# Output gates spread over four slots, their second slab in the float tiles, and adaLN weights loaded in the branch slots of the first group

## The chip, the cores and the metric

One Trainium2 chip, all eight cores, the same program on each core with its own part of the batch: one prompt of 2048 tokens and 16 sample sequences of 8 tokens. The cores exchange nothing. The metric is the device time of the slowest core in microseconds (us).

## The reference, cut to what matters

Two layers of a decoder trunk. Each layer has a mixer with two parallel branches (RG-LRU and GLA), sigmoid merge gates, an output projection, and a ConvFFN; both halves take shift, scale and gate from a conditioning vector (adaLN).

```python
mod = (silu(c) @ p['ada_w'] + p['ada_b'])[:, None, :]          # 6 x 1024 columns
sh1, sc1, g1, sh2, sc2, g2 = split(mod, 6)
h = rmsnorm(x, norm_mix_g) * (1 + sc1) + sh1
xl, gl, q, k, v, og, lr, mga, mgb = split(h @ p['w_in'])
xc = causal_conv(xl)                                            # branch A: conv + RG-LRU
hl = rg_lru(xc);  yA = hl * gelu(gl)
o = gla(q, k, v, log_alpha(lr))                                 # branch B: chunked state S
yB = rmsnorm(o, gla_norm_g) * silu(og)                          # og: the output gates
merged = sigmoid(mga) * (yA @ w_branch_a) + sigmoid(mgb) * (yB @ w_branch_b)
x = x + g1 * (merged @ w_out)
h = rmsnorm(x, norm_ffn_g) * (1 + sc2) + sh2
x = x + g2 * ((silu(causal_conv(ug)) * uv) @ ffn_w_down)        # ug, uv = halves of h @ ffn_w_up
```

## The kernel before, in words

**Stages.** The sequence is cut into three groups of columns that pass one after the other: groups 0 and 1 have 768 prompt tokens each, group 2 has 512 prompt tokens and the 128 sample tokens. For each group `g` and layer `l` five stages follow one another: branches, merge, out, up, down. A group is worked in two blocks `b` of 384 columns. Features stand on the partitions. TensorE (PE) works each stage's projections as eight matmuls of 128x128 by 384 (`proj`, L471).

**Slots.** The branches run in eight slots `u` (`pe_branches`, `act_branches`, `dve_branches`, `pool_branches`). Slot `u` holds one third-quarter `u // 2` of the LRU channels and block `u % 2`. On PE a slot is: gate branch `gl` (three projections), state tile work `tb` and transposes `tn`, the LRU gate matmuls (`pe_gates`, L1141), the next slot's `xl` (three projections), the next tile's `ta`, and then what fills the slot: `v` and heads in slots 0 and 1, the sixteen output gate projections `og` in slots 2 and 3 (eight each), and the first two merge gates `G` (four projections each) in slots 5 and 6 (`GATES`, L313). ACT follows each slot with gelu, tanh, exp, sqrt, and then Silu for `og` (L892) or tanh for `G` (L1513). DVE has the conv taps, the scans (L1263 to L1292), the state update `S` (L958), the norm of o (L1008) and yB (L1026). In slot 7 PE has only the LRU gates; the last transposes `tn` come behind it. A slot is counted below from its first LRU gate matmul to the next slot's.

**Weights.** Every load is issued from POOL's queue in program order and casts f32 to bf16. Five slab buffers of 1 MB (bf16) are called A to E, in an order that turns with the stage; `place_slabs` says by hand which weight follows which in a buffer, and a load waits on POOL (L556) until PE is through with the buffer's last user. Slab `og1` has buffer D behind `gl0`; `gl2` has A behind `og0`; `mg01` (the weights of merge gates 0 and 1) has D behind `og1`. Three buffers of 512 KB in `R2` (`scgs`, where q and k lie during the branches) hold merge gate weights 2 to 7 and the adaLN blocks. POOL also casts the conv's output (`pool_xcb`, L1206), on which the LRU gates wait, and the state (`pool_Sb`, L968).

**adaLN.** A layer's adaLN weights are 24 blocks `h` of 512 KB. A block is sixteen matmuls of 17 columns (`pe_mod`, L586), one DVE addition (`dve_mod`, L592), and for blocks 8 to 11 one more operation (L597). Eight blocks run at the start. `MODS` puts the others into the stages of group 0: twelve in the merge of layer 0, twelve in its up and down, sixteen in the merge of layer 1. In a merge two of them stand behind the merge gates of each of the eight chunks `m`, and POOL issues their loads between those of the merge gate weights (L1577) and of the branch slabs `ab`.

**Merge.** For each chunk and block, PE does A (twelve matmuls on yA, L1532) and B (eight on yB, L471), in the order (0,0), (1,0), (0,1), (1,1), (2,0) and so on; behind (m,1) come the gates of chunk m+2 (32 matmuls on weights in `R2`). `pool_merge` issues for each m the gate weights m+2 and then slab `ab(m+5)`, which waits for the buffer of `ab(m)`.

**Float tiles.** `GF` is one array of eight float tiles of 128x384. The heads of slot 0 use them, the last of them until DVE's `kd` of block 1, head 3; then nothing until the merge gates.

**PSUM banks.** A ring hands out banks in turn by the count of its takes: ring G has banks 5 to 7, ring L 3 and 4, ring `all` 0 to 7. The merge, the up stage, the first eight adaLN blocks and those of the merges and of the up stage take from `all`; other takes of a stage from it come to a multiple of eight. During `out` the sums of squares of the next norm lie in banks 6 and 7 (block 0 and block 1) until DVE has scaled that block (L681; in group 2 L692).

Of the kernel before, what the change touches and what calls it, by code (L numbers as in the profile page):

```python
# [13 lines left out]
D = 1024  # L14
# [147 lines left out]
def program(book):  # L162
# [37 lines left out]
    with ExitStack() as ctx:  # L200
# [28 lines left out]
        KD = [[R2[:, (4 + h) * n:(5 + h) * n] for h in range(4)] for n in GN]  # L229
        scg_t = [R2[:, i * 2048:(i + 1) * 2048] for i in range(3)]  # L230
# [57 lines left out]
        landed = [sig("landed%d" % i, 16) for i in range(5)]  # L288
        landed_mg = [sig("landed_mg%d" % i, 16) for i in range(3)]
# [23 lines left out]
        GATES = [{5: [0], 6: [1]}] * 2 + [{8: [0, 1]}]  # L313

        SH = {3: [0], 4: [1], 5: [2], 6: [3]}

# [26 lines left out]
        scgs = Ring([(scg_t[i], landed_mg[i]) for i in range(3)])  # L343
        gfs = Ring(gf_t)
# [18 lines left out]
        def place_slabs(l, g):  # L363
# [30 lines left out]
            for mo in range(8):  # L394
# [3 lines left out]
        MODS = {("mrg", 0, 0): [(0, h) for h in range(8, 20)],  # L398
                ("ffn", 0, 0): [(0, h) for h in range(20, 24)] + [(1, h) for h in range(0, 8)],
                ("mrg", 1, 0): [(1, h) for h in range(8, 24)]}  # L400

        def mods_at(name, l, g, i, n):
            hs = MODS.get((name, l, g), [])
            per = -(-len(hs) // n)
            return hs[i * per:(i + 1) * per]

        def place(l, g):
# [24 lines left out]
            for u in range(8):  # L432
                for ci in range(3):
# [6 lines left out]
                    if BLOCKS[g][u % 2][3]:  # L440
                        xps.give((l, g, u, ci), lru_dve, l, g, "conv", u, ci)
            for m in range(8):
# [5 lines left out]
                for (lm, h) in mods_at("mrg", l, g, m, 8):  # L448
                    scgs.give(("mod", lm, h), mod_pe, lm, h)
# [24 lines left out]
        def slab(name, l, g):  # L474
            t, land = slabs.of(name, l, g)
# [83 lines left out]
        def pool_mod_first(e):  # L559
            for i in range(4):  # L560
                t, land = slabs.of("mod", 0, i)
                e.dma_start(out=t[:, 0:2048], in_=dada[0, 2 * i]).then_inc(*land.up("mod", 0, i, 0))
                e.dma_start(out=t[:, 2048:4096], in_=dada[0, 2 * i + 1]).then_inc(*land.up("mod", 0, i))

        def pool_mod(e, l, h):
            t, land = scgs.of("mod", l, h)
            wait_if(e, scgs.before("mod", l, h))
            e.dma_start(out=t, in_=dada[l, h]).then_inc(*land.up("mod", l, h))

        def pe_mod(e, l, h, name="all"):  # L570
            if (l, h) == (0, 0):
                e.wait_ge(*set_act.at("sc"))
            if l == 0 and h < 8:
                t, land = slabs.of("mod", 0, h // 2)
                e.wait_ge(*land.at("mod", 0, h // 2))
                wv = slab_k(t[:, 2048 * (h % 2):2048 * (h % 2) + 2048], 8, 256)
            else:
                t, land = scgs.of("mod", l, h)
                e.wait_ge(*land.at("mod", l, h))
                wv = slab_k(t, 8, 256)  # L580
            ps, was = banks.take(name, ("mod", l, h), mod_dve, l, h)
# [1560 lines left out]
```

## Time and profile before

| what | us |
|---|---|
| median of three runs | 3562.87 |
| the three runs | 3508.10, 3562.87, 3584.67 |
| the profiled execution | 3509.59 |
| its span on the slowest core (core 5) | 3508.0 |
| spans of the other cores | 3463.5 to 3486.9 |
| PE busy (matmul), share of the span | 2919.0, 83% |
| DVE busy | 1945.7, 55% |
| ACT busy | 1618.5, 46% |

The profile is one execution on core 5. A busy share is a mean over stages that have different limits. "Idle before <-X" is the time in which an engine stood still ahead of an instruction, and X is what ended it. PEclk is the share of TensorE's full clock that was granted in a stretch.

### The profile page before, as it was taken

What the parts mean: (1) busy time and instruction counts of PE and PEld (TensorE: products, weight loads), DVE (VectorE), ACT (ScalarE), POOL (GpSimd) and SP (SyncE); (2) the same over time, 40 slices, a digit from 0 to 9 for tenths busy, and PEclk for the clock granted to TensorE, in tenths of its full rate; (3) what the DMA queues carried; (4) which work ended last, traced back from release to release, by engine and by line L of the source; (5) the groups of instructions that cost most, each with busy time, mean ns of one, the idle gap of its engine ahead of it and who ended that gap; (6) DMA issues with size and microseconds to landing.
All of it is one profiled execution on the core that took longest, in us unless ns stands there. A gap on an engine that the chain in (4) does not pass through costs nothing.

```text
span 3508.0 us, 58448 instructions; the slowest of 8 cores (3463.5 to 3508.0 us)
## 1 busy us (share of the span) xinstructions
PE 2919.0 (83%) x17960; PEld 1682.5 (48%) x17960; DVE 1945.7 (55%) x4126; ACT 1618.5 (46%) x3231; POOL 464.8 (13%) x762
## 2 busy tenths in 40 slices
PE   4986999987789987699988789988667898766988
PEld 2443556444455544355544355554335565423666
DVE  3566264467346466636456735555663655675374
ACT  3665153576234466515256624436442444634252
POOL 2121101012100012100002200001220000131000
PEclk9879999999999999999999899998768999967999
DMA  8425968451976552355544165454447464545654
GB/s 151 72 48 105 149 117 146 92 95 29 177 155 98 93 116 48 89 104 96 102 87 91 29 137 120 87 117 92 117 126 150 89 115 99 107 131 152 120 97 93
DMA packets 115230, 371.51 MB, mean 106 GB/s; under 512 B 12048, under 2 KB 59376, under 8 KB 100336
## 3 DMA queue, kind: packets, MB, share of 16 engines
q0 software_dynamic: 51456, 284.88, 46.9%
q1 hardware_dynamic: 63472, 82.90, 7.5%
q8 instruction: 154, 2.52, 0.3%
q14 instruction: 148, 1.21, 0.1%
HBM read 615.33 MB, written 37.25 MB: 186 GB/s over the span
## 4 chain that ended last, share of the span: by engine, by line
PE 60%; DMA 11%; DVE 10%; ACT 9%; issue 8%; POOL 1%; DVEq 0%; ACTq 0%; SPq 0%; POOLq 0%
PE ps L471 36%; PE ps L1787 9%; DMA R<-w_mg 5%; PE ps L870 3%; PE ps L1532 3%; PE ps L1619 3%; PE ps L1141 2%; DMA slab<-w_qv 2%; DMA o_gl<-GF 1%; ACT xT L1230 1%; ACT xT L1242 1%; DMA R<-ada_t 1%; DVE R L1285 1%; DVE R L1189 1%; DVE GF L681 1%
## 5 line engine op out<-in xcount | busy, mean ns | idle before, releaser
L471 PE MATMUL ps<-hT,slab 128*128 128x384 bf16 (+5 forms) x8448 | 1427.6, 330 | 155.9 <-ACT U L892 32.7
L471 PEld LDWEIGHTS ps<-hT,slab 128*128 128x128 bf16 x8448 | 835.0, 100 | 726.3 <-issue 254.2
L1738 DVE SCALAR_TENSOR_TENSOR GF<-ps,vecs,GF 128x384 f32<-128x384 f32 (+1 forms) x528 | 302.2, 573 | 223.9 <-ACT GF L1706 154.8
L1787 PE MATMUL ps<-U,slab 128*128 128x384 bf16 (+1 forms) x2112 | 336.8, 319 | 7.2 <-DVE GF L1738 3.7
L1706 ACT ACTIVATE GF<-ps,vecs 128x384 f32<-128x384 f32 (+1 forms) x264 | 172.4, 653 | 347.5 <-PE ps L471 346.5
L1189 DVE SCALAR_TENSOR_TENSOR R<-ps,vecs,R 128x384 f32<-128x384 f32 (+1 forms) x432 | 247.5, 573 | 47.6 <-DVE R L1193 1.4
L661 ACT ACTIVATE xb<-xT 128x384 bf16<-128x384 f32 (+1 forms) x192 | 96.4, 504 | 374.8 <-DVE xT L1595 313.4
L1787 PEld LDWEIGHTS ps<-U,slab 128*128 128x128 bf16 x2112 | 206.7, 98 | 127.4 <-issue 12.5
L1560 DVE SCALAR_TENSOR_TENSOR GF<-GF,ps 128x384 f32<-128x384 f32 (+1 forms) x192 | 101.9, 532 | 297.3 <-PE ps L1532 229.1
L1513 ACT ACTIVATE GF<-ps 128x384 f32<-128x384 f32 (+1 forms) x192 | 87.2, 475 | 374.2 <-PE ps L471 325.1
L1595 DVE SCALAR_TENSOR_TENSOR xT<-ps,modT,xT 128x384 f32<-128x384 f32 (+1 forms) x192 | 109.7, 572 | 269.7 <-PE ps L1787 224.7
L471 PE MATMUL ps<-hT,R 128*128 128x384 bf16 (+1 forms) x1152 | 196.9, 331 | 44.7 <-DMA R<-w_mg 44.7
L1141 PE MATMUL ps<-xb,slab 128*128 128x384 bf16 (+1 forms) x672 | 166.1, 358 | 53.6 <-ACT xT L1218 24.2
L1532 PE MATMUL ps<-U,slab 128*128 128x384 bf16 (+1 forms) x1152 | 205.9, 331 | 3.8 <-DVE U L1292 2.6
L1230 ACT ACTIVATE xT<-ps,der 128x384 f32<-128x384 f32 (+1 forms) x288 | 157.9, 563 | 57.9 <-PE ps L1141 40.4
L471 PEld LDWEIGHTS ps<-hT,R 128*128 128x128 bf16 x1152 | 115.2, 101 | 124.2 <-issue 62.3
L471 PE MATMUL ps<-U,slab 128*128 128x384 bf16 (+1 forms) x768 | 139.0, 326 | 27.1 <-DVE U L1026 27.1
L1206 POOL CAST xb<-R 128x384 bf16<-128x384 f32 (+1 forms) x144 | 83.5, 587 | 527.5 <-DVE R L1189 448.7
L1532 PEld LDWEIGHTS ps<-U,slab 128*128 128x128 bf16 x1152 | 116.2, 102 | 74.3 <-issue 15.4
L1285 DVE TENSOR_TENSOR_SCAN R<-xT,HS 128x384 f32<-128x384 f32 (+1 forms) x144 | 137.1, 952 | 19.3 <-DVE xT L1265 16.6
L870 PE MATMUL ps<-slab,hT 128*128 128x512 bf16 x544 | 132.8, 403 | 16.7 <-DMA slab<-w_qv 12.0
L968 POOL TENSOR_SCALAR Sbf<-S,Dt 128x256 bf16<-128x256 f32 x128 | 126.0, 998 | 128.6 <-PE ps L946 106.7
(192 smaller groups left out, 3501.7 us busy)
## 6 DMA issues: line engine op xcount, KB each, us to landing
slab<-w_up POOLq DMA_DIRECT2D x66, 1024.0 KB, 9.0
slab<-w_qv POOLq DMA_DIRECT2D x36, 1024.0 KB, 11.3
slab<-w_dn POOLq DMA_DIRECT2D x48, 704.0 KB, 7.4
slab<-w_ab POOLq DMA_DIRECT2D x48, 640.0 KB, 8.1
slab<-w_xl POOLq DMA_DIRECT2D x24, 992.0 KB, 9.3
slab<-w_gl POOLq DMA_DIRECT2D x24, 992.0 KB, 13.2
R<-ada_t POOLq DMA_DIRECT2D x40, 512.0 KB, 11.2
R<-w_mg POOLq DMA_DIRECT2D x36, 512.0 KB, 9.7
```

The source lines that it names most:

```text
L471: mm = e.matmul(out[:, :w], lhsT=wv[:, k, col0:col0 + 128], rhs=src[:, k, c0:c0 + w], start=k == 0, stop=k == kc - 1)
L870: mm = e.matmul(ps, lhsT=hT[:, k, 3 + t * 128:3 + (t + 1) * 128], rhs=wv[:, k, :], start=k == 0, stop=k == 7)
L968: e.tensor_scalar(out=Sbf[l][:, h, :], in0=S32[l][:, h, :], scalar1=Dt[:, h, t:t + 1], scalar2=None, op0=MUL).then_inc(*gla_pool.up(l, g, ...
L1141: mm = e.matmul(ps[:, :w], lhsT=wv[:, pi, :], rhs=xbs.of("xcb", l, g, u, k)[:, :w], start=ii == 0, stop=ii == len(prs) - 1)
L1189: op = e.scalar_tensor_tensor(out=xc[:, :pw], in0=ps[:, j:j + pw], scalar=wj, in1=xc[:, :pw], op0=MUL, op1=ADD)
L1230: e.activation(out=ring.of(l, g, u, ci)[:, :w], in_=banks.of(name, l, g, u, ci)[:, :w], func=AF.Tanh, scale=0.5, bias=dr[:, col + c:col + ...
L1285: e.tensor_tensor_scan(out=xc[:, :pw], data0=T[:, :pw], data1=M[:, :pw], initial=HS[l][:, c:c + 1], op0=MUL, op1=ADD).then_inc(*lru_dve.up ...
L1532: mm = e.matmul(PA[:, :w], lhsT=wv[:, k, :], rhs=yAT[g][:, k, c0:c0 + w], start=k == 0, stop=k == 11)
L1595: op = e.scalar_tensor_tensor(out=xs, in0=ps[:, :pw], scalar=modT[l][:, gate_off + mo, 0:1], in1=xs, op0=MUL, op1=ADD)
L1706: e.activation(out=cv[:, :w], in_=ps[:, 2:2 + w], func=AF.Identity, scale=vec[l][:, V_FCW + 44 + f:V_FCW + 45 + f], bias=vec[l][:, V_FCB + ...
L1738: op = e.scalar_tensor_tensor(out=cv[:, :pw], in0=ps[:, j:j + pw], scalar=wj, in1=cv[:, :pw], op0=MUL, op1=ADD)
L1787: mm = e.matmul(ps[:, :w], lhsT=wv[:, k, :], rhs=actT[g][:, k, c0:c0 + w], start=k == 0, stop=k == 21)
```

## The change

The sixteen output gate projections of groups 0 and 1 go into slots 2 to 5, four each: chunks 0 to 3 of block 0, chunks 4 to 7 of block 0, and the same of block 1. Behind the third of them PE takes the next slot's first `gl` projection, and then the fourth. The merge gates 0 and 1 move from slots 5 and 6 to slots 6 and 7. Slab `og1` goes to the float tiles 0 to 5, loaded once `kd` of block 1, head 3 is done, on which POOL now waits. `gl2` moves to buffer D, `mg01` to A behind `og0` and its load from slot 3 to slot 4; `ab1` and `ab2` change buffers, so that `ab2`, issued in slot 7, waits for merge gate 1 of slot 7. In group 0 thirteen adaLN blocks of each layer are loaded and used in slots 1 to 5 (1, 5, 1, 5, 1): one buffer for them in `GF` (`modgs`), and pairs in slab buffers (D and B in slot 2, C and E in slot 4). Their matmuls stand behind the third output gate, in a bank of ring L; DVE adds them behind the next conv. In group 0 `xl2` is therefore issued in slot 2, and `xl3` and `gl3` in slot 4. The merges hold no adaLN block any more; fourteen stand in up and down of layer 0. Group 2 keeps its order.

```diff
+        og1_t, modg_t = GF[:, 0:4096], GF[:, 4096:6144]
-        GATES = [{5: [0], 6: [1]}] * 2 + [{8: [0, 1]}]
+        GATES = [{6: [0], 7: [1]}] * 2 + [{8: [0, 1]}]
+        def og_items(g, u):
+            if smp(g):
+                return [(4 * (u - 2) + cc, b) for cc in range(4) for b in range(2)] if u in (2, 3) else []
+            return [(4 * (u % 2) + cc, u // 2 - 1) for cc in range(4)] if 1 < u < 6 else []
+        def mods_br(l, g, u):
+            if g or u > 5:
+                return []
+            places = ["", "g", "gDDBB", "g", "gCCEE", "g"]
+            h = (8, 10)[l] + sum(len(s) for s in places[:u])
+            return [(h + i, x) for i, x in enumerate(places[u])]
...
-        MODS = {("mrg", 0, 0): [(0, h) for h in range(8, 20)],
-                ("ffn", 0, 0): [(0, h) for h in range(20, 24)] + [(1, h) for h in range(0, 8)],
-                ("mrg", 1, 0): [(1, h) for h in range(8, 24)]}
+        MODS = {("ffn", 0, 0): [(0, h) for h in range(21, 24)] + [(1, h) for h in range(0, 10)] + [(1, 23)]}
```

In the slot loops of `pe_branches` and `dve_branches`:

```diff
-                pe_gl(e, l, g, u)
+                pe_gl(e, l, g, u, range(1 if og_items(g, u - 1)[3:] and not smp(g) else 0, 3))
...
-                elif u < 4:
-                    pe_og(e, l, g, u - 2)
+                pe_og(e, l, g, og_items(g, u)[:3])
+                if mods_br(l, g, u):
+                    pe_mods(e, l, [h for h, _ in mods_br(l, g, u)], "L")
+                if og_items(g, u) and not smp(g):
+                    pe_gl(e, l, g, u + 1, [0])
+                pe_og(e, l, g, og_items(g, u)[3:])
                 for m in GATES[g].get(u, []):
                     pe_G(e, l, g, m, "G")
...
                 if u < 7:
                     dve_conv(e, l, g, u + 1)
+                for h, _ in mods_br(l, g, u):
+                    dve_mod(e, l, h)
```

In `pool_branches`:

```diff
             put("gl1")
+            if not smp(g):
+                e.wait_ge(*gla_dve.at(l, g, "kd", 1, 3))
+            mods(1, "g")
...
                     put("og0")
-                    put("og1")
-                elif u == 3:
+                    if smp(g):
+                        put("og1")
+                    else:
+                        e.dma_start(out=og1_t, in_=dwqv[l, 5]).then_inc(*landed_og.up(l, g))
+                elif u == 3 and g > 0:
                     put("xl3")
                     put("gl3")
...
                 if u < 7:
                     pool_xcb(e, l, g, u + 1)
-                if u == 1:
+                mods(u + 1, "BCDE")
+                mods(u + 1, "g")
+                if u == (1 if g else 2):
                     put("xl2")
-                elif u == 2:
+                if u == 2:
                     put("gl2")
-                elif u == 3:
+                if u == 4 and g == 0:
+                    put("xl3")
+                    put("gl3")
+                if u == (3 if smp(g) else 4):
                     t, land = slabs.of("mg01", l, g)
```

## Rows read from the trace of the kernel before

**Rows 1.** Windows of slots 2 and 6 (group 1, layer 0), slot 6 (layer 1): stretch, length, busy us.
```profile
1310.40:1342.37 31.97, 25.50 (x147) 13.66 (x147) 19.58 (x36) 21.38 (x41) 6.37 (x9) 0.95 0.17 27
1425.20:1449.49 24.29, 19.01 (x126) 10.56 (x123) 20.24 (x37) 18.41 (x36) 5.90 (x8) 1.00 0.01 2
1980.86:2008.06 27.20, 21.92 (x126) 11.56 (x124) 20.18 (x37) 18.41 (x36) 5.91 (x8) 0.87 0.01 1
```

**Rows 2.** Timeline of PE, slot 2 of group 1, layer 0: start, us, work, idle before.
```profile
1327.53 10.81 PE L471 MATMUL ps<-hT,slab 128*128 128x384 bf16 x56 [2.99 <-ACT U L892]
1339.05 1.47 PE L471 MATMUL ps<-hT,slab 128*128 128x384 bf16 x8 [0.70 <-ACT xT L1218]
```

**Rows 3.** Timeline of ACT, same slot.
```profile
1325.60 1.28 ACT L892 ACT_TABLE_LOAD   x1
```

**Rows 4.** Timeline of PE, end of slot 4 of group 1, layer 0.
```profile
1398.92 0.37 PE L941 MATMUL ps<-U,atm 128*128 128x256 bf16 x1 [2.62 <-DVE S L958]
```

**Rows 5.** Windows of slots 2 to 6, both layers: sum of group 0, of group 1.
```profile
sum 284.70, PE 226.99 PEld 119.83 DVE 204.18 ACT 195.35 POOL 67.43; mean PE 113.49 PEld 59.91 DVE 102.09 ACT 97.67 POOL 33.72
...
sum 282.70, PE 219.67 PEld 116.79 DVE 201.49 ACT 194.92 POOL 68.34; mean PE 109.83 PEld 58.39 DVE 100.74 ACT 97.46 POOL 34.17
```

**Rows 6.** Windows from slot 7 to `out`: PE, PEld, DVE, ACT, POOL, PEclk, DMA share, GB/s.
```profile
306.65:434.33 127.68, 101.47 (x737) 59.41 (x735) 47.16 (x101) 25.55 (x48) 17.28 (x32) 0.91 0.92 160
872.39:1005.96 133.57, 103.07 (x802) 61.20 (x799) 49.29 (x107) 25.55 (x48) 19.39 (x36) 0.91 0.93 163
1449.49:1565.74 116.25, 94.80 (x545) 54.34 (x543) 43.83 (x81) 25.56 (x48) 10.96 (x20) 0.90 0.60 123
2008.06:2118.01 109.95, 93.02 (x545) 53.53 (x543) 43.81 (x81) 25.56 (x48) 11.27 (x22) 0.92 0.65 130
```

**Rows 7.** Timeline of PE, merge of group 0, layer 0.
```profile
339.21 0.96 PE L586 MATMUL ps<-scT,R 128*128 128x17 bf16 x32
...
351.26 6.92 PE L471 MATMUL ps<-hT,R 128*128 128x384 bf16 x32 [7.82 <-DMA R<-w_mg]
```

**Rows 8.** Timeline of PE, group 1: slot 7 and first B (layer 0), first merge gates (layer 1).
```profile
1459.69 1.87 PE L1018 MATMUL ps<-identb,ONB 128*128 128x128 bf16 x16 [5.90 <-DVE ONB L1008]
...
1474.07 2.72 PE L471 MATMUL ps<-U,slab 128*128 128x384 bf16 x8 [9.43 <-DVE U L1026]
...
2042.47 5.40 PE L471 MATMUL ps<-hT,R 128*128 128x384 bf16 x32
```

**Rows 9.** Timeline of ACT, the square roots of slot 7, group 1, layer 0.
```profile
1462.87 1.35 ACT L1252 ACTIVATE xT<-xT 128x384 f32<-128x384 f32 x3
```

**Rows 10.** Timeline of POOL, slot 7 and merge of group 1, layer 0.
```profile
1455.38 0.55 POOL L1577 DMA_DIRECT2D R<-w_mg  x1
1484.19 0.53 POOL L556 DMA_DIRECT2D slab<-w_ab  x1 [28.27 <-PE ps L471]
```

**Rows 11.** DMA: traffic of 702 to 730 us; issue to landing, 1451 to 1456 us.
```profile
DMA packets 574, 4.23 MB, mean 151 GB/s; under 512 B 55, under 2 KB 55, under 8 KB 189
...
R<-w_mg POOLq DMA_DIRECT2D x1, 512.0 KB, 10.7
```

**Rows 12.** Line 592, DVE's adaLN addition: ns min/median/max.
```profile
L592 DVE TENSOR_TENSOR modT<-ps,vecs x48: 182/194/195, 31.5 to 1005.5; 128x34 f32<-128x34 f32 x48
```

**Rows 13.** Timeline of PE, start of up: group 1 layer 0, group 2 layer 0.
```profile
1597.29 3.05 PE L471 MATMUL ps<-hT,slab 128*128 128x386 bf16 x9 [2.54 <-DVE GF L681]
...
2769.05 3.16 PE L471 MATMUL ps<-hT,slab 128*128 128x258 bf16 x14 [8.07 <-DVE GF L692]
```

**Rows 14.** Windows, group 0: slots 0 and 1 of both layers; slot 0 on core 3.
```profile
97.34:160.63 63.29, 59.02 (x269) 27.12 (x268) 29.24 (x58) 42.05 (x72) 7.74 (x13) 0.81 0.59 98
678.46:733.71 55.25, 49.39 (x270) 24.48 (x268) 30.28 (x59) 41.68 (x72) 7.74 (x13) 1.00 0.62 105
...
97.30:131.20 33.90, 29.50 (x159) 14.29 (x158) 17.04 (x34) 27.02 (x47) 4.77 (x8) 1.00 0.46 71
```

**Rows 15.** Waits of POOL: us in total, times, longest.
```profile
POOL R L568 <- PE ps L586: 120.8, 14, 15.9
```

More of the change, by code:

```diff
@@ L441, in place @@
                         xps.give((l, g, u, ci), lru_dve, l, g, "conv", u, ci)
+            if not smp(g):
+                for i in range(6 if g else 8):
+                    gfs.free[i] = (gla_pe, (l, g, "og", 7, 1))
             for m in range(8):
@@ L474, in slab @@
         def slab(name, l, g):
+            if name == "og1" and not smp(g):
+                return og1_t, landed_og.at(l, g)
             t, land = slabs.of(name, l, g)
@@ L559, in pool_mod_first @@
         def pool_mod_first(e):
[L560 to L563, printed above, removed]
+            for h in range(8):
+                pool_mod(e, 0, h)
         def pool_mod(e, l, h):
-            t, land = scgs.of("mod", l, h)
-            wait_if(e, scgs.before("mod", l, h))
@@ L568, in pool_mod, with pe_mods @@
-            e.dma_start(out=t, in_=dada[l, h]).then_inc(*land.up("mod", l, h))
+            ring, key, half = mod_at[(l, h)]
+            t, land = ring.of(*key)
+            if half == 0:
+                wait_if(e, ring.before(*key))
+            e.dma_start(out=t[:, 2048 * half:2048 * half + 2048], in_=dada[l, h]).then_inc(*land.up("mod", l, h))
         def pe_mod(e, l, h, name="all"):
-            if (l, h) == (0, 0):
+            pe_mods(e, l, [h], name)
+        def pe_mods(e, l, hs, name):
+            if hs[0] == 0 and l == 0:
@@ L583, in pe_mod @@
-            pv = ps[:, 0:34].rearrange("p (m s) -> p m s", s=17)
-            for mi in range(2):
-                for k in range(8):
-                    mm = e.matmul(pv[:, mi, :], lhsT=wv[:, k, mi * 128:(mi + 1) * 128], rhs=scT[:, k, :], start=k == 0, stop=k == 7)
-            mm.then_inc(*mod_pe.up(l, h))
+            ps, was = banks.take(name, ("mods", l, hs[0]), mod_dve, l, hs[-1])
+            wait_if(e, was)
+            for i, h in enumerate(hs):
+                ring, key, half = mod_at[(l, h)]
+                t, land = ring.of(*key)
+                e.wait_ge(*land.at("mod", l, key[2] if ring is not slabs else key[2] + 1))
+                wv = slab_k(t[:, 2048 * half:2048 * half + 2048], 8, 256)
+                pv = ps[:, 34 * i:34 * i + 34].rearrange("p (m s) -> p m s", s=17)
+                mod_in[(l, h)] = pv, hs[-1]
+                for mi in range(2):
+                    for k in range(8):
+                        mm = e.matmul(pv[:, mi, :], lhsT=wv[:, k, mi * 128:(mi + 1) * 128], rhs=scT[:, k, :], start=k == 0, stop=k == 7)
+                mm.then_inc(*mod_pe.up(l, h))
@@ L1147, in pe_gl @@
             t, landed_ = slab("gl%d" % g3, l, g)
-            if b == 0:
+            if b == 0 and 0 in chunks:
                 e.wait_ge(*landed_)
-            for ci in range(3):
+            for ci in chunks:
                 ps, was = banks.take("L", ("gl", l, g, u, ci), lru_act, l, g, "ge", u, ci)
```

101 lines of the change are left out of this document (53 added, 48 removed).

## The prediction, made before the changed kernel was run

> **What bounds the kernel now.** I read the windows slot by slot first, then PE's timeline inside a slot, then the merges, and last POOL's queue and the clock.
>
> A slot takes either about 32 us or about 24. Slot 2, with eight output gate projections, has 32.0 us, of which PE works 25.5; slot 6, with four merge gate projections, has 24.3, with PE at 19.0 and DVE at 20.2 [rows 1]. So the slot with fewer projections is not short of PE. At its end PE waits 2.62 us for DVE's state update, which stands behind a scan [rows 4]: about 24.3 us is the floor that DVE's chain sets. Above it a slot pays for PE. In slot 2 PE has a hole of 2.99 us in the middle: three gates fill the three banks of ring G, and the fourth has to wait until ACT is through its square roots and has loaded the Silu table [rows 2, 3]. Behind the gates it waits another 0.70 us for gelu [rows 2].
>
> From slot 7 to `out` the four stages of groups 0 and 1 take 127.7, 133.6, 116.3 and 110.0 us. The two of group 0 run the DMA engines at a share of 0.92 and 0.93, those of group 1 at 0.60 and 0.65 [rows 6]. In group 0 the weights of a merge gate came 7.82 us late, while two adaLN blocks took PE only 0.96 us [rows 7]: there the adaLN blocks cost as traffic, not as matmuls. The rest of such a stretch is slot 7, where PE does nothing for 5.90 us and then, after one A, for another 9.43 us [rows 8].
>
> **Output gates.** No projection is added; four move from slot 2 to 4 and four from slot 3 to 5, the merge gates from 5 and 6 to 6 and 7. All of slots 2 to 6 then carry four. At full clock four projections ran in 24.3 us, at a granted clock of 0.87 in 27.2 [rows 1]. The `gl` projection put ahead of the fourth gate falls into the 2.99 us hole (8 matmuls at 5.40/32 = 0.169 us are 1.35 us [rows 8]), and its bank was freed by a tanh long before. New is one Silu load of 1.28 us [rows 3] and the way back to gelu in slots 4 and 5. In slot 4 ACT has the time, since DVE's conv and scan end the slot [rows 4]; without that cover four stages with two such slots would cost 8 x 1.28 = 10 us. I take 25.2 us for a slot, nearer to the floor, because the one row at 27.2 is the one at the lower clock. Twenty slots: 20 x 25.2 = 504.0 against 284.70 + 282.70 = 567.40 [rows 5]: **-63.4**. Bounds: 486 (24.3 each, -81) and 544 (27.2 each, -23).
>
> **adaLN blocks in group 0.** Thirteen a layer, at 0.48 us of PE each [rows 7] and 0.194 us of DVE [rows 12]. In slots 2 and 4 the 2.4 us of PE for five blocks lie in the same hole, but DVE is the floor and takes 5 x 0.194 = 1.0 us and as much again for the waits between and the halvings of blocks 8 to 11: 2 us a slot; slots 1, 3, 5 at 0.5. That is 5.5 us a layer, **+11**. POOL issues fourteen more loads in the branches per layer, at 0.55 us each [rows 10], between casts and state updates that wait for DVE or PE: nothing, unless such a load has to wait for a buffer (rival c).
>
> Their landing: PE wants the five blocks of slot 2 about 14.6 us into it. In layer 1 the queue moved 151 GB/s over 702 to 730 us [rows 11]; with six blocks of 0.52 MB more and `xl2` of 1.0 MB moved out of the way, 2.1 MB or 14 us more stand in it, and I put the last block 4 us late there, **+4** (bounds 0 and 8). In layer 0 the slots are longer. That length is this core's low clock, 63.3 against 55.3 us in slots 0 and 1 for the same work [rows 14], and I leave 8 us of it in layer 0's slots 2 to 6: **+8** (0 and 8). `xl2` and `xl3`, now issued behind the blocks, have some 10 us until PE wants them; a late one stops PE.
>
> On the landing a rule speaks otherwise. In the Trainium skill, "DMA: Bandwidth & Descriptors", section "Anatomy of one DMA", a load from GpSimd takes 2.0 us plus its bytes at 436 GB/s. By that a block of 512 KB lands in 3.2 us (an estimate), no block is late, and the sum is 4 us lower, 3408. The trace disagrees: 10.7 us for such a load, behind others [rows 11].
>
> **Slot 7 and the merge.** PE gets the four projections of merge gate 1 into its idle time. Count from slot 7's start (1449.49 in group 1, layer 0). Three run from +10.2, when the norm of o frees a bank [rows 8], to +14.3. The fourth waits until ACT, whose roots end at +14.7 [rows 9], has loaded a table and read the first: +16.5; it ends at +17.9. The transposes (1.87) end at +19.8. Before, they ended at +12.1, but PE stood until +24.6 then for a bank that held transposed values, at B of (0,0) [rows 8]. From `all` 8 + 12 + 9 = 29 takes had come by then, which starts a merge at bank 5; now it is 8 + 11 = 19, bank 3, and two As and a B go ahead of the first held bank. Three pairs A, B (60 x 0.169 = 10.1) end at +29.9; then come the gates of chunk 2. Their weights are the new lateness: their load stands on POOL behind `ab2`, which now waits for +17.9 instead of going at +1.9, so it is issued at +19.6 instead of +5.9 [rows 10], and lands, three `ab` loads ahead of it, some 10.7 to 13 us later [rows 11]: +32.8. Next on POOL is `ab5`, which waits for the end of the third pair as it did (28.27 us [rows 10]), so the weights of chunk 3 come as before. From the gates of chunk 2 to `out` a merge without adaLN took 2118.0 - 2042.5 = 75.5 us [rows 6, 8]. Together 108.3; I take 110 for a share of lower clock (0.90 to 0.92 in all four [rows 6]). All four alike: 440 against 487.45 [rows 6]: **-47.5**. Bounds: 106 (weights in time, -63) and 118 (a weight as late as the 7.82 us once seen [rows 7], -15).
>
> **Up.** At bank 5 PE runs two projections and then waits for bank 7, where a sum of squares still lies: 2.54 us in three stages and about 8 in two of group 2, one row each [rows 13]. At bank 3 it has four projections ahead of it. That fills the 2.5 us three times and gives about 1.8 us twice (16 matmuls of 258 columns at 0.169 x 258/384): **-11** (0 and -12.5). Two more adaLN blocks in up and down of layer 0: **+1**.
>
> **The sum.** -63.4 + 11 + 4 + 8 - 47.5 - 11 + 1 = -97.9. The profiled execution took 3509.59, of it 1.6 us outside the span: **3411.7, say 3412**. It is the low end of the three runs (3508.1 to 3584.67); their median lies 1.5% above it. A median as far above would be 3464.
>
> **Rivals.**
> (a) The freed slots stay at 27.2 us, as slot 6 of group 1, layer 1 [rows 1]: 40 us less gain, 3452. For it: low clock came in slots with four projections. Against it: the holes shrink.
> (b) The merges stay fed late, 118 us each: 3444. For it: POOL's queue is in order and `ab2` now holds it. Against it: the DMA share of 0.6.
> (c) Slower: the adaLN loads hold POOL. Each waits for PE to have used its buffer, and behind it wait the casts and the weights `xl2`, `gl2`, `xl3`, `gl3`, then PE. Such waits came to 120.8 us in 14, 15.9 the longest [rows 15]. Ten slots with 15.9 each are +159, 3571; from 9.8 us each all the gain is gone. Against it: in a slot the blocks are used before the next cast is due.
> (d) Slower by the clock. On this core the same slots cost 63.3 us at a granted 0.81 and 55.3 at 1.00 (2.4 GHz), a factor of 1.146; core 3 had 1.00 for the first [rows 14]. If PE, less idle now, were held at 0.81 in all four branch and merge stretches (527 + 440 us) that costs 141 us: 3553; held in the other stages too, it goes past 3580. The Trainium skill, "TensorE: Matmul & The Clock Gate", section "The HAM clock gate", says that a die goes to 13/16 of the clock once three of its cores run dense matmuls; on this trace core 3's die did not, and up ran at 1.00 where PE is never idle.
> (e) The change doesn't do what it says: slots 2 and 3 give up what 4, 5 and 7 take, and the adaLN blocks cost in the branches what they free: about 3500.
>
> **How the numbers follow.** Forecast 0.54, (a) 0.16, (b) 0.13, (c) 0.05, (d) 0.05, (e) 0.07. The line for faster by over 2%, about what a measurement of this kernel tells from no change, is 3439. The forecast's own range, 3370 to 3450, lies below it for most: 0.46 of 0.54; (a) and (b) are near it and give 0.10. Faster 0.56, slower 0.05 from (c) and (d), within 2% the rest, 0.39. All bounds at their best give 3365, at their worst 3495. The range of 3365 to 3490 holds the forecast, (a), (b) and a median that lies 1.5% high, and leaves out (c), (d) and (e).
>
> **What would show it.** Slots 2 to 6 at 24 to 26 us with a hole under 2 us ahead of the fourth gate; in group 0 slots 2 and 4 some 2 to 6 us longer. Slot 7 to `out` near 110 us in all four stages, with the DMA share near 0.6, and a short wait for the weights of chunk 2. Up's first wait gone in group 0 layer 1 and group 1. It is wrong if PE waits for adaLN blocks, `xl2` or `xl3` in group 0, if slots 4 and 5 grow past 27, or if a granted clock of 0.81 spreads.

## The result, and the profile of the changed kernel

The changed kernel took 3457.5, 3457.8 and 3460.9 us; its ratio to the kernel before is 0.985, 95% interval 0.982 to 0.988. The forecast was 3412 us. (The comparison sets aside executions in which the cores of one die ran at a lower clock than those of the other; so 3508.1 and 3514.2 us stand for the kernel before in it, not the median of 3562.87, and all times below are read in the same way.) The span of the profiled execution fell from 3508.0 to 3456.0 us: -52, where the sum had said -98. The time lies inside the range, but one of the forecast gains did not come.

Two gains of the three came. First, slots 2 to 6, windows of the changed kernel (core 0): stretch, length, busy us of PE, PEld, DVE, ACT and POOL, PEclk, DMA share, GB/s. The first two lines are both layers of group 0, the next two of group 1.

```profile
150.82:285.96 135.14, 107.65 (x797) 59.23 (x796) 104.62 (x209) 97.83 (x188) 37.43 (x52) 0.94 0.60 96
721.34:856.14 134.80, 106.88 (x795) 59.24 (x793) 104.23 (x206) 98.02 (x187) 37.26 (x52) 0.94 0.51 96
...
1282.41:1407.62 125.21, 98.16 (x604) 53.05 (x604) 100.67 (x184) 97.54 (x188) 33.98 (x44) 0.97 0.24 45
1832.79:1958.60 125.81, 99.25 (x604) 53.23 (x603) 100.78 (x185) 97.79 (x188) 34.05 (x44) 0.96 0.24 45
```

Together 520.96 against 567.40 [rows 5], -46.4; the sum had -63.4 + 11 + 4 + 8 = -40.4. The up stage gave more than forecast (below). The missing gain is in the third part. From slot 7 to `out`, the same four stretches as [rows 6]:

```profile
286.00:419.90 133.90, 100.32 (x578) 56.70 (x576) 43.69 (x83) 27.52 (x54) 10.95 (x20) 0.86 0.56 107
856.10:984.00 127.90, 99.07 (x579) 56.40 (x577) 43.62 (x83) 27.65 (x54) 11.02 (x20) 0.88 0.54 112
1407.62:1538.92 131.30, 99.77 (x577) 56.34 (x575) 44.16 (x83) 27.48 (x52) 10.94 (x20) 0.88 0.54 110
1958.60:2087.40 128.80, 99.22 (x578) 56.26 (x576) 43.42 (x81) 27.38 (x52) 11.35 (x22) 0.88 0.55 111
sum 521.90, PE 398.38 PEld 225.68 DVE 174.88 ACT 110.03 POOL 44.25; mean PE 99.60 PEld 56.42 DVE 43.72 ACT 27.51 POOL 11.06
```

521.9 us where the prediction had 440 and the kernel before 487.45 [rows 6]: these four stages became 34 us longer, not 47 shorter. All four are alike, as forecast, but at 130 and not at 110. PE works about 99 us in each and stands still for 29 to 34. The DMA engines are less busy (0.54 to 0.56) than before in any of the four [rows 6]. In the list of PE's waits over the whole span the weights of the merge gates lead (us in total, times, longest); the first line is the changed kernel, the second the kernel before.

```profile
PE ps L508 <- DMA R<-w_mg: 101.0, 18, 13.5
...
PE ps L471 <- DMA R<-w_mg: 44.7, 20, 7.8
```

Where it falls, in PE's timeline of the merge of group 1, layer 0 (start, us, work, idle before): the gates of chunk 2 and of chunk 4.

```profile
1450.05 7.22 PE L508 MATMUL ps<-hT,R 128*128 128x384 bf16 x32 [13.26 <-DMA R<-w_mg]
...
1481.09 7.06 PE L508 MATMUL ps<-hT,R 128*128 128x384 bf16 x32 [8.84 <-DMA R<-w_mg]
```

And POOL's timeline of the same stretch:

```profile
1427.99 1.66 POOL L595 DMA_DIRECT2D slab<-w_ab  x3 [18.46 <-issue]
1429.62 0.56 POOL L1635 DMA_DIRECT2D R<-w_mg  x1
1437.33 0.53 POOL L595 DMA_DIRECT2D slab<-w_ab  x1 [7.15 <-PE ps L508]
1437.85 0.54 POOL L1635 DMA_DIRECT2D R<-w_mg  x1
1472.79 0.53 POOL L595 DMA_DIRECT2D slab<-w_ab  x1 [34.41 <-PE ps L508]
1473.31 0.54 POOL L1635 DMA_DIRECT2D R<-w_mg  x1
```

There are two waits of POOL, not one. The first: `ab2`, `ab3`, `ab4` and behind them the weights of chunk 2 (L1635, 1429.62) go 22.0 us into slot 7, since `ab2` has to wait for merge gate 1 (the profile names no releaser for this wait, it says "issue"; that it is the buffer is read from `place_slabs`, and the first experiment tests it); those weights land 20.2 us later, at 1449.81. The second: `ab6` waits 34.41 us, and behind it stand the weights of chunk 4, issued at 1473.31, 1.1 us after PE was ready for them. The prediction had the first, too small, and not the second.

My theory is that the order of issues on POOL made the loss, at these two places. The rival is that it was bytes: that the merge is bound by what the DMA engines bring at some 110 GB/s, and that mending the order only makes another slab late.

### The profile page after: what moved, and what is told of

The parts are those of the page before. It is cut to its first block, busy times and chain, and to the rows that moved or that the text cites. A ratio compares the mean times of both kernels' runs of the same rounds, so it can differ in the third digit from the quotient of the medians.

```text
span 3456.0 us, 58413 instructions; the slowest of 8 cores (3422.6 to 3456.0 us)
## 1 busy us (share of the span) xinstructions
PE 2866.5 (83%) x17942; PEld 1661.4 (48%) x17960; DVE 1941.1 (56%) x4126; ACT 1624.2 (47%) x3239; POOL 462.4 (13%) x762
## 4 chain that ended last, share of the span: by engine, by line
PE 60%; DMA 11%; DVE 10%; ACT 8%; issue 8%; POOL 1%; DVEq 0%; ACTq 0%; SPq 0%; POOLq 0%
PE ps L508 36%; PE ps L1843 9%; DMA R<-w_mg 6%; PE ps L1596 4%; PE ps L914 3%; PE ps L1675 3%; DVE R L1232 2%; PE ps L1184 2%; DMA o_gl<-GF 2%; ACT xT L1273 1%; DMA GF<-sg_s 1%; PE ps L699 1%; DVE R L1227 1%; DMA slab<-ada_t 1%; DVE R L1328 1%
## 5 line engine op out<-in xcount | busy, mean ns | idle before, releaser
L508 PE MATMUL ps<-hT,slab 128*128 128x384 bf16 (+4 forms) x8192 | 1366.1, 326 | 156.9 <-ACT xT L1261 27.9
L508 PEld LDWEIGHTS ps<-hT,slab 128*128 128x128 bf16 x8192 | 801.7, 99 | 698.7 <-issue 254.9
L1843 PE MATMUL ps<-U,slab 128*128 128x384 bf16 (+1 forms) x2112 | 337.2, 319 | 1.3 <-DVE GF L1794 0.8
L508 PE MATMUL ps<-hT,R 128*128 128x384 bf16 (+1 forms) x1152 | 201.9, 337 | 101.3 <-DMA R<-w_mg 101.0
L1232 DVE SCALAR_TENSOR_TENSOR R<-ps,vecs,R 128x384 f32<-128x384 f32 (+1 forms) x432 | 247.4, 573 | 47.5 <-DVE R L1236 1.4
L1184 PE MATMUL ps<-xb,slab 128*128 128x384 bf16 (+1 forms) x672 | 158.3, 341 | 57.3 <-ACT xT L1261 26.2
L508 PEld LDWEIGHTS ps<-hT,R 128*128 128x128 bf16 x1152 | 116.2, 102 | 184.5 <-issue 127.3
L1596 PE MATMUL ps<-U,slab 128*128 128x384 bf16 (+1 forms) x1152 | 195.4, 320 | 0.0
L1778 ACT ACTIVATE GF<-GF 128x384 f32<-128x384 f32 (+1 forms) x264 | 131.3, 497 | 14.0 <-DVE GF L1794 9.2
L1811 DVE TENSOR_TENSOR U<-GF,ps 128x384 bf16<-128x384 f32 (+1 forms) x264 | 137.0, 522 | 0.1
## 6 DMA issues: line engine op xcount, KB each, us to landing
slab<-w_gl POOLq DMA_DIRECT2D x24, 992.0 KB, 12.8
```

The source lines that it names most:

```text
L508: mm = e.matmul(out[:, :w], lhsT=wv[:, k, col0:col0 + 128], rhs=src[:, k, c0:c0 + w], start=k == 0, stop=k == kc - 1)
L1184: mm = e.matmul(ps[:, :w], lhsT=wv[:, pi, :], rhs=xbs.of("xcb", l, g, u, k)[:, :w], start=ii == 0, stop=ii == len(prs) - 1)
L1232: op = e.scalar_tensor_tensor(out=xc[:, :pw], in0=ps[:, j:j + pw], scalar=wj, in1=xc[:, :pw], op0=MUL, op1=ADD)
L1596: mm = e.matmul(PA[:, :w], lhsT=wv[:, k, :], rhs=yAT[g][:, k, c0:c0 + w], start=k == 0, stop=k == 11)
L1778: e.activation(out=cv[:, :w], in_=cv[:, :w], func=AF.Silu).then_inc(*ffn_act.up(l, g, "silu", f, b))
L1811: e.tensor_tensor(out=actT[g][:, f, c0:c0 + w], in0=gfs.of("cv", l, g, f, b)[:, :w], in1=banks.of("uv", l, g, f, b)[:, :w], op=MUL).then_i ...
```

## The experiments

In the runs beside the experiments the kernel before took 3479 to 3523 us, median 3489; each ratio is to those on the same chip. The changed kernel's 3459 us, with which the times below are compared, come from the first comparison, on another chip; on a chip of the experiments it took 3461 (below).

**`ab2` behind the weights of chunk 2.** The slab is issued behind the first merge gate load, no longer ahead of it.

```diff
                 elif u == 7:
-                    if not smp(g):
-                        put("ab2")
                     put("ab3")
...
                     e.dma_start(out=t, in_=dwmg[l, m + 2]).then_inc(*land.up("mg", l, g, m + 2))
+                if m == 0 and not smp(g):
+                    pool_slab(e, "ab2", l, g, dwab[l, 2], 2560)
```

> One edit to the changed kernel: slab ab2 of the merge is issued on POOL behind mg2 and no longer ahead of it. In the changed kernel mg2 is issued 22.0 us into the last slot of g1 l0 and lands 20.2 us later, and the gates of chunk 2 wait 13.26 us for it. Theory M (the order of issues on POOL: ab2 waits for the gates of chunk 1, and ab3, ab4 and mg2 stand behind it): mg2 is issued before 12 us into the slot, its wait falls below 3 us in each of the four merges, and the time by 4 x 10 to 12, to 3411 to 3420; the waits for mg4 (8.8) stay. Rival B (the merge is bound by what the DMA engines bring, 107 to 112 GB/s in this stretch): mg2 lands earlier but another slab later, the stretch from slot 7 to the projection keeps its 128 to 134 us, and the time stays within 10 us of 3459.

Measured: 3443.1 us (two runs), ratio 0.986 (0.978 to 0.994). That is 16 us less than the changed kernel, not 40 to 48. The windows sum and PE's waits in the merge of group 1, layer 0 (core 3):

```profile
sum 501.90, PE 401.39 PEld 226.81 DVE 174.74 ACT 110.10 POOL 44.19; mean PE 100.35 PEld 56.70 DVE 43.68 ACT 27.53 POOL 11.05
```

```profile
1427.47 5.40 PE L508 MATMUL ps<-hT,R 128*128 128x384 bf16 x32
...
1440.73 6.78 PE L508 MATMUL ps<-hT,R 128*128 128x384 bf16 x32 [4.61 <-DMA R<-w_mg]
...
1463.01 7.57 PE L508 MATMUL ps<-hT,R 128*128 128x384 bf16 x32 [9.01 <-DMA R<-w_mg]
```

The weights of chunk 2 are now issued 7.7 us into slot 7, and their wait is gone, as theory M had it (first line, no idle time). But PE now comes sooner to chunk 3, and the weights of that come no sooner: they stand behind `ab5`, which goes when PE is through with a slab. So 4.61 us come back there, and chunk 4 still waits 9.01. Of a wait removed only a part was gained. Theory M did not have that, and on this run alone rival B was not excluded.

**`ab6` behind `ab1`.** The other place: `ab6` and `ab7` change buffers, and with them the first two slabs of the up stage.

```diff
-put(("BADECBAD" if smp(g) else "BDAECBAD")[m], "ab%d" % m, ...)
+put(("BADECBAD" if smp(g) else "BDAECBDA")[m], "ab%d" % m, ...)
-put("BADECBADECB"[j], "up%d" % j, ...)
+put(("BADECBADECB" if smp(g) else "BDAECBADECB")[j], "up%d" % j, ...)
```

> One edit to the changed kernel: ab6 takes buffer D behind ab1, and ab7 buffer A behind ab2 (the two change places, and the first two slabs of the up projection with them), so that ab6 waits for the first half of chunk 1 and no longer of chunk 2, and mg4, behind it on POOL, too. Theory M: the wait of the gates of chunk 4 for mg4 (8.84 us in g1 l0) falls below 2 us in four merges, and the time by 4 x 7 to 9, to 3424 to 3431; the wait of 11 to 13 us at chunk 2 stays. Rival B (bytes, not order): ab7 or mg5 comes late instead, the stretch stays at 128 to 134 us, and the time within 10 us of 3459.

Measured: 3417.7 us, ratio 0.978 (0.972 to 0.984): 41 us less than the changed kernel, somewhat more than expected. The four stages took 479.6 us, 42 less. The same two places, chunks 2 and 4 of group 1, layer 0 (core 7):

```profile
1433.06 8.30 PE L508 MATMUL ps<-hT,R 128*128 128x384 bf16 x32 [14.14 <-DMA R<-w_mg]
...
1456.18 5.40 PE L508 MATMUL ps<-hT,R 128*128 128x384 bf16 x32
```

Chunk 4 doesn't wait any more, chunk 2 does as before. Nothing came late in its place: rival B falls for this place. The buffer of `ab6` cost more than the wait that the prediction had seen coming.

**Both.**

> Both edits of the two runs before. Theory M: the two waits add, the stretch from slot 7 to the projection comes to 106 to 114 us in each group and layer (127.8 to 133.9 in the changed kernel), and the time to 3370 to 3390. Rival B: once the slabs come sooner the DMA engines are the bound at some 110 GB/s, the gain of the two is less than that of the better one plus 10 us, and the time is above 3400.

Measured: 3396.4 us, ratio 0.972 (0.967 to 0.977). Slot 7 to `out` (core 5):

```profile
290.00:403.10 113.10, 97.60 (x579) 56.17 (x577) 43.67 (x83) 27.72 (x54) 10.96 (x20) 0.94 0.65 125
840.30:951.40 111.10, 96.68 (x579) 55.79 (x577) 43.59 (x83) 27.65 (x54) 10.94 (x20) 0.95 0.64 129
1375.60:1488.50 112.90, 97.57 (x578) 55.89 (x575) 44.11 (x83) 27.43 (x52) 10.95 (x20) 0.95 0.66 129
1905.20:2019.20 114.00, 98.44 (x579) 56.23 (x577) 43.42 (x81) 27.41 (x52) 11.29 (x22) 0.94 0.64 126
```

The four stages are at the 110 us of the prediction, within 4; the time is 16 us below the forecast. The gain is 63 us against the changed kernel, about the sum of the two (16 + 41), and the DMA engines bring the same bytes at 125 to 129 GB/s instead of 107 to 112. It is somewhat less than theory M said (3370 to 3390); what was seen in the first run is still there, a wait at chunk 3 (all waits for `w_mg` come to 48.0 us over the whole span):

```profile
1418.56 6.90 PE L508 MATMUL ps<-hT,R 128*128 128x384 bf16 x32 [5.27 <-DMA R<-w_mg]
```

**Both, and every merge gate load one step earlier.** The three buffers allow it: the load of chunk 3 goes ahead of `ab5`, that of chunk 4 ahead of `ab6`, and so on.

```diff
+            if not smp(g):
+                mg(2)
+                pool_slab(e, "ab2", l, g, dwab[l, 2], 2560)
             for m in range(8):
-                if m < 6:
-                    t, land = scgs.of("mg", l, g, m + 2)
...
+                i = m + 2 if smp(g) else m + 3
+                if i < 8:
+                    mg(i)
```

> Both edits, and each w_mg load of the merge one step earlier on POOL (mg3 ahead of ab5, mg4 ahead of ab6, and so on; three buffers hold them). With both edits the gates of chunk 3 still wait 5.27 us and those of chunk 6 2.07 us in g1 l0 for w_mg issued 12 us before. Theory M (issue time decides): these waits go in four merges, 111 to 114 us become 104 to 108, and the time falls by 15 to 30 us, to 3365 to 3380. Rival B (at 125 to 129 GB/s the DMA engines are now the bound): a slab of ab2 to ab5 comes late instead, and the time stays within 8 us of 3395.

Measured: 3357.4 and 3356.6 us, ratio 0.962 (0.958 to 0.966): 39 us less again, more than expected, and the fastest of all versions here. The windows and the wait (core 3):

```profile
287.30:389.70 102.40, 94.56 (x578) 55.33 (x575) 43.70 (x83) 27.55 (x54) 10.91 (x20) 0.97 0.74 137
826.70:929.10 102.40, 94.50 (x577) 55.21 (x575) 43.59 (x83) 27.61 (x54) 10.90 (x20) 0.97 0.76 139
1352.00:1455.70 103.70, 95.14 (x578) 55.22 (x575) 44.15 (x83) 27.41 (x52) 10.95 (x20) 0.97 0.76 139
1876.30:1978.60 102.30, 95.42 (x578) 55.52 (x575) 43.39 (x81) 27.50 (x52) 11.25 (x22) 0.97 0.73 140
sum 410.80, PE 379.61 PEld 221.28 DVE 174.83 ACT 110.07 POOL 44.02; mean PE 94.90 PEld 55.32 DVE 43.71 ACT 27.52 POOL 11.00
```

```profile
PE ps L508 <- DMA R<-w_mg: 13.6, 6, 3.4
```

521.9 us have become 410.8, the wait 101.0 has become 13.6, and the traffic rises to 137 to 140 GB/s. Rival B is out: the bytes are the same, and the DMA engines bring them sooner once POOL issues them sooner. The time fell by 102 us against the changed kernel, the four stages by 111.

**The output gates alone.** The adaLN blocks go back to the merges and to the up stage of group 0, with the `MODS` of before; POOL's order there is that of group 1.

```diff
-            if g or u > 5:
+            if g >= 0:
                 return []
...
-        MODS = {("ffn", 0, 0): ...}
+        MODS = {("mrg", 0, 0): [(0, h) for h in range(8, 20)],
+                ("ffn", 0, 0): [(0, h) for h in range(20, 24)] + [(1, h) for h in range(0, 8)],
+                ("mrg", 1, 0): [(1, h) for h in range(8, 24)]}
```

> The output gates in four slots of four alone: the adaLN blocks of the first group go back into its merges and its up projections, as in the kernel before, and POOL's order in the first group is that of the second. Theory: the adaLN move is nearly neutral. Slots 2 to 6 of the first group fall from 135 to 125 us in each layer (-20), its merges grow by 12 and 16 blocks of 0.96 us, of which some lie in the waits for mg2 and mg4 (+5 to +28): 3440 to 3467. Rival: the adaLN move is what gained the 52 us, since it empties the merges: 3485 to 3500.

Measured: 3512 to 3530 us, ratio 1.009 (1.006 to 1.013): slower than the kernel before, and slower than both expectations. Slot 7 to `out` (core 0):

```profile
276.70:434.10 157.40, 110.74 (x771) 63.25 (x768) 47.21 (x101) 27.57 (x54) 17.31 (x32) 0.85 0.75 131
856.20:1018.00 161.80, 114.74 (x835) 65.71 (x832) 49.24 (x107) 27.64 (x54) 19.45 (x36) 0.86 0.76 134
1447.60:1578.40 130.80, 102.46 (x577) 57.31 (x575) 43.81 (x81) 27.38 (x52) 10.95 (x20) 0.88 0.55 109
2000.60:2129.50 128.90, 100.63 (x577) 56.74 (x575) 43.77 (x81) 27.38 (x52) 11.27 (x22) 0.89 0.54 111
```

These four take 578.9 us, 91 more than before [rows 6]. The slots, 497.3 us in all, had gained 70 [rows 5]. So the spreading of the output gates by itself is a loss of 32 to 39 us with this order of the `ab` slabs.

**The output gates alone, with both edits on POOL.**

> The output gates in four slots of four alone (the adaLN blocks stay in the merges and up projections of the first group, as in the kernel before), with mg2 ahead of ab2 and with ab6 behind ab1 on POOL. It tells what the adaLN move is worth by itself once POOL's order is mended. Theory M: most of the 60 us between the changed kernel and the output gates alone came from loads in POOL's queue, not from the blocks: the second group's merges come to 110 to 114 us (129 to 131 with the output gates alone), the first group's to 120 to 135 (157 and 162), and the time to 3405 to 3440, so that the adaLN move is worth 10 to 45 us of the distance to 3395. Rival: the first group's merges stay above 150 us, since the buffers that adaLN blocks share with w_mg are what holds them, and the time above 3455.

Measured: 3440.9 us, ratio 0.986 (0.983 to 0.989), 1 us above the band of theory M. The windows (core 1):

```profile
276.70:407.40 130.70, 106.48 (x770) 61.92 (x768) 47.34 (x101) 27.64 (x54) 17.34 (x32) 0.91 0.89 156
833.40:969.30 135.90, 109.29 (x833) 63.88 (x831) 49.00 (x107) 27.60 (x54) 19.40 (x36) 0.91 0.90 160
1399.80:1513.40 113.60, 98.35 (x577) 56.18 (x575) 43.82 (x81) 27.41 (x52) 10.93 (x20) 0.94 0.64 124
1935.80:2050.50 114.70, 98.43 (x578) 56.05 (x576) 43.78 (x81) 27.41 (x52) 11.29 (x22) 0.94 0.63 124
```

The same two edits gain 86 us here, 84 of them in these four stages (578.9 to 494.9). What is left between it and the version with the adaLN move (3396.4) is the worth of that move: 45 us. By stages: the two merges of group 0 -42 (266.6 to 224.2), slots 2 to 6 of group 0 +21 (250.4 to 271.0), and from `out` to down -17 (856.5 to 839.9): together -38 of the 45. The last is the bank shift, which comes with the move, since the adaLN blocks of the merges take banks too (next experiment).

**The ring of banks.** Both ways: the changed kernel with the ring moved on by two at the end of the first up stage (base 5 again), and the kernel before with it moved on by six (base 3).

```diff
                     for (lm, h) in mods_at("ffn", l, g, j - 2, 12):
                         pe_mod(e, lm, h)
+            if (l, g) == (0, 0):
+                banks.i["all"] += 2
```

In the kernel before the last line adds 6.

> The changed kernel with the ring of PSUM banks moved on by two at the end of the first up projection, so that every later stage begins in the bank in which it began before the change. Theory: the up projections of the five stages behind it go back from 142.2 to 147 us (first two groups) and from 130 to 134 us (last group), because a chunk again waits at a bank; the time rises by 20 to 26 us, to 3475 to 3490 on the chip of the first comparison. Rival: the 5 us of each came from the adaLN blocks that left, or from the slabs of the up projection; the stages stay at 142 and the time within 6 us of the changed kernel.

> The kernel before with the ring of PSUM banks moved on by six at the end of the first up projection, so that every later stage begins in the bank in which it begins behind the change. Nothing else is changed. Theory: the five up projections behind it fall from 147 to 142 us and from 134 to 130, and the time by 20 to 26 us against the kernel before on the same chip (0.6 to 0.8%). Rival: the banks are not the cause; no change beyond 6 us.

Measured: the changed kernel with base 5 took 3481 to 3494 us, ratio 1.000 (0.998 to 1.003): 29 us more than the changed kernel. The kernel before with base 3 took 3465.7 us, one run, 21 below the median of the kernel before. The start of the up stage of group 1, layer 0: changed kernel (core 0), then with base 5 (core 6), then the kernel before with base 3 (core 0).

```profile
1565.17 7.06 PE L508 MATMUL ps<-hT,slab 128*128 128x386 bf16 x41 [0.40 <-ACT hT L752]
```

```profile
1565.79 2.78 PE L508 MATMUL ps<-hT,slab 128*128 128x386 bf16 x16 [0.40 <-ACT hT L752]
1571.21 19.03 PE L508 MATMUL ps<-hT,slab 128*128 128x386 bf16 x105 [2.65 <-DVE GF L725]
```

```profile
1571.45 13.80 PE L471 MATMUL ps<-hT,slab 128*128 128x386 bf16 x73 [0.51 <-ACT hT L708]
```

In group 1 the wait of [rows 13] for the bank of the sum of squares goes with base 3 and comes back with base 5, in either kernel. From `out` to down the five later stages take 688.4 us in the changed kernel and 709.9 with base 5; 710.3 in the kernel before and 691.3 with base 3.

**The changed kernel once more, on a chip of the experiments.**

> The changed kernel once more, beside the runs of the kernel before on the chip of the experiments. The first comparison gave 3457.5 against 3508.1 and 3514.2, and in the profile of the kernel before a core ran the first slots of the first layer at a granted clock of 0.81, which the changed kernel did not show; on the chip of the experiments the kernel before takes 3479 to 3497. Theory: some 20 us of the 52 were that clock and not the change, the changed kernel takes 3452 to 3465 here too, and the change gains 25 to 35 us (0.7 to 1.0%). Rival: the ratio holds on any chip, and the changed kernel takes 3430 to 3440 here.

Measured: 3461.2 us, one run, where the kernel before took 3484 to 3507, median 3490.7: 30 us or 0.8%. The changed kernel took within 4 us of the first comparison. The kernel before was some 20 us slower there. So the change is worth 30 to 52 us; in the larger number stands a low clock on one core of the kernel before ([rows 14], and "The rest" below).

**The four blocks of the slabs ahead of the one in the float tiles.** On the fastest version, for slots 2 and 4 of group 0.

```diff
-            places = ["", "g", "gDDBB", "g", "gCCEE", "g"]
+            places = ["", "g", "DDBBg", "g", "CCEEg", "g"]
```

> The kernel with both edits and w_mg one step earlier, with one edit more: in slots 2 and 4 of the first group TensorE takes the four adaLN blocks of the slabs ahead of the block in the float tiles, which was the first and waits (2.81 us in slot 2, 1.97 us in slot 4 of layer 0, its load landing 22 us after its issue behind those four). Theory: those waits go, with the slower matmuls behind them, 2 to 6 us of each slot, and the time falls by 5 to 15 us from 3357. Rival: the block only waits for the same landing later, or the four wait for theirs: no change beyond 4 us.

Measured: 3357.5 and 3360.8 us, no gain. Waits for adaLN loads and for DVE's addition (`modT`) over the whole span (core 6):

```profile
PE ps L628 <- DMA GF<-ada_t: 2.0, 1, 2.0
PE ps L508 <- DVE modT L636: 12.2, 7, 2.7
```

On core 3 of the fastest version they had been 6.2 in 3 and 9.6 in 5. The wait for the load shrank by 4 us, and that for the bank which DVE frees after the addition grew by about 3. The rival held.

## Why the prediction was wrong where it was

That the time fell into the range of 3365 to 3490 is no success of the sum. By stages the merges came out 82 us worse than their term, the slots 6 and the up stage 8 to 11 us better, and the range was wide enough to hold that. (Its upper end is a little low too: with all bounds at their worst the terms give some 3499, not 3495.)

**Right: the slots.** The hole ahead of the fourth gate is 2.99 us in [rows 2]. In slot 2 of group 1, layer 0 the changed kernel has 1.69 us there (first line), since a `gl` projection goes ahead of it; the wait for gelu behind it has become 1.23 from 0.70:

```profile
1299.49 2.78 PE L508 MATMUL ps<-hT,slab 128*128 128x384 bf16 x16 [1.69 <-ACT U L935]
1303.49 1.47 PE L508 MATMUL ps<-hT,slab 128*128 128x384 bf16 x8 [1.23 <-ACT xT L1261]
```

A slot of group 1 came to 251.0/10 = 25.1 us (25.2 forecast). Rival (a), 27.2 us, is out. Group 0 took 269.9 - 251.0 = 19 us more over both layers, for which the sum had 11 + 4 + 8 = 23. The sum was near, where it lies was not: the 8 stood for layer 0, which took as long as layer 1, and slots 3 and 5, put at 0.5 us each for the blocks, took 25.2 and 28.3 us in layer 0 and 29.8 and 29.7 in layer 1. In three of these four PE waits 2.3 us for DVE's addition of a block, which frees a bank of ring L (`PE ps L508 <- DVE modT`; 0.8 us in the fourth), a wait that the prediction did not have. So one of its signs of being wrong came true, slot 5 of group 0 beyond 27 us. Waits for late loads were small (blocks in the slots 3.8 us, `xl2` and `xl3` 5.6 us over the whole span), so rival (c) is out. Slots 2 to 6 were granted a clock of 0.94 to 0.97 and the four stages behind them 0.86 to 0.88, where (d) had 0.81 in all. Rival (e) is out, since the slots fell by 46 us.

**Mis-sized: the up stage.** The mechanism was right and the term too small: -11 against -19 to -22 by stages. I counted the wait alone, 2.54 us; a stage lost 2 to 5, 4.4 on average. With base 5 the 105 matmuls behind the wait took 0.181 us each and not 0.169, another 1.3 us. In group 2, layer 0 the wait for such a bank is still 7.86 us where I expected some 6, and yet the stage fell from 135.0 to 130.3: PE's busy time by 2.7 us, at a granted 0.97 where it had been 0.95, and a wait of 1.76 us for DVE ahead of down that is gone. Why is open.

**Wrong: slot 7 and the merge, -47.5 forecast, +34 measured.** Two links of that chain failed.

The first is "lands, three `ab` loads ahead of it, some 10.7 to 13 us later: +32.8". Up to there the chain held: PE was through with its three pairs at +29.2 (+29.9 forecast). The issue came at +22.0 (+19.6 forecast), and the landing took 20.2 us, so the weights were there at +42.2 and the wait was 13.26 us instead of the 2.9 that the prediction counts. I had the duration from the same load in the kernel before, with the same three slabs ahead of it [rows 11]. What was new is what ran beside it. SP reloads x 23.8 us into slot 7, before and after the change. The four loads went out at +1.9 to +5.9 before, well ahead of that; now they go out at +20.4 to +22.0 and share the DMA engines with x. The DMA view of that stretch of the changed kernel, 1428 to 1450 us; of a later issue in the same trace, 1474.2 to 1475 us, with three loads just ahead of it and no x; and of the version with both edits, 1382 to 1404 us (issues, KB each, median us to landing):

```profile
xT<-x SPq DMA_DIRECT2D x8, 384.0 KB, 23.1
...
R<-w_mg POOLq DMA_DIRECT2D x2, 512.0 KB, 19.8
```

```profile
R<-w_mg POOLq DMA_DIRECT2D x1, 512.0 KB, 12.8
```

```profile
xT<-x SPq DMA_DIRECT2D x8, 384.0 KB, 7.5
...
R<-w_mg POOLq DMA_DIRECT2D x1, 512.0 KB, 12.3
```

In the last the load stands behind two slabs and lands before SP begins with x. So behind two or three other loads it took 10.7 to 12.8 us, and 20.2 with x beside. Some 7 us of the 20 go with x: in the 22 us of the first view 1.26 MB of x moved at 187 GB/s in all, which would be 6.7 us (an estimate). No run takes x away alone. The fit of the Trainium skill, "DMA: Bandwidth & Descriptors", section "Anatomy of one DMA", which gave 3.2 us as an estimate, is off by more here than in [rows 11]; it has a term for the load's own bytes and none for loads ahead or beside.

The second link is "so the weights of chunk 3 come as before. From the gates of chunk 2 to `out` a merge without adaLN took 75.5 us". It took 1538.92 - 1450.05 = 88.9. I carried a stretch over from the kernel before without asking whether POOL's order in it was still the same. It was not: the change lets `ab1` and `ab2` change buffers. The slab that follows in buffer A, `ab6`, therefore waits for `ab2`'s last use and no longer for `ab1`'s, one chunk of PE work later. I had listed the exchange of buffers, and used it for `ab2` alone. The 13.4 us more are, within 0.4, the 8.84 at chunk 4, 1.41 at chunk 6, and 1.82 + 1.66 because the gates behind both waits ran in 7.22 and 7.06 us instead of 5.40 [rows 8].

That such a wait stands on POOL itself, ahead of all that follows there, fits what the same section of the Trainium skill says: a semaphore wait happens on the issuing sequencer before the transfer is handed on. The trace agrees; no load behind `ab6` was issued during its 34.41 us.

Rival (b) had the right mechanism and named `ab2`, at 118 us a stage. With both links at their measured size it would have been 130. My evidence against it, the DMA share of 0.6, was no evidence: it was 0.54 to 0.56 while PE waited for weights, and 0.73 to 0.76 once they were issued earlier.

**The rest.** In the first comparison 7.6 us of the 52 lie in slots 0 and 1 of group 0, layer 0, 63.3 before at a granted 0.81 [rows 14] and 55.7 after. The sum had left this stretch out. Other cores of the kernel before ran them at 1.00 [rows 14], so this is not a gain of the change. Another 13.7 us lie in branches and merge of group 2, layer 0 (365.6 to 351.9), which the change leaves as they were; in that one execution of the kernel before they took its other cores 352.7 to 360.2 us. Together they come to 21.3 us, about what the first comparison is larger by than the later one.

## What to carry to other kernels

When a buffer is given to another user, follow its chain to the end of the stage: not only the load that takes it, but the one after that, and whatever stands behind either in the same queue. A queue in program order hands each wait on to loads that have their buffers free; put first in it what is wanted first. And when one late load is mended, look for the next in the same queue: here a wait of 13 us was worth 4 until the ones behind it were mended too, and the three edits together were worth 102 us, two to three times what the change itself was worth.

## What the runs showed of the hardware

A long wait of PE cost more than its length. The 32 matmuls of the gates of a chunk take 5.40 us with no wait ahead of them. Behind waits of 4.61, 5.27, 8.84, 9.01, 13.26 and 14.14 us in the rows above they took 6.78, 6.90, 7.06, 7.57, 7.22 and 8.30 us; behind 1.41 us in the changed kernel and 2.07 us in the version with both edits, 5.39. Two stretches of the changed kernel behind the wait of 13.26 us:

```profile
1450.05:1452.00 1.95, 1.95 (x7) 0.94 (x8) 0.00 (x0) 0.00 (x0) 0.00 (x0) 0.50 1.01 253
...
1454.00:1460.35 6.35, 6.35 (x40) 3.79 (x39) 0.56 (x1) 1.47 (x3) 0.00 (x0) 1.00 0.77 268
```

The granted clock was 0.50 (1.2 GHz) in the first and 1.00 (2.4 GHz) in the second. The Trainium skill, "TensorE: Matmul & The Clock Gate", section "Part 1: The HAM clock gate", says that the lower level, 1.2 GHz, is the default, and that activity releases it to 2.4 GHz; these two stretches agree with it. Over whole stretches from slot 7 to `out` the granted clock was 0.86 to 0.88 in the changed kernel, 0.94 to 0.95 with both edits and 0.97 in the fastest version, and PE's busy time for the same matmuls went from 99.6 to 97.6 to 94.9 us a stage. Of the 111 us that the four stages lost, 19 are PE's own busy time.
